# Up-projection of the second and third MLP with high and low activations side by side in one 512-column operand

### Which function is being tuned?

```python
def sq_relu_mlp(h, w1, w2):            # h 256 x 1024, w1 1024 x 4096, w2 4096 x 1024
    return jnp.square(jax.nn.relu(h @ w1)) @ w2
# second block
f = jnp.square(jax.nn.relu(u @ w_up[l])) @ w_down[l]
```

### What was edited?

In m1 and m2 (not m0), the high and low parts of the activations lie side by side in one tile, and the high weights multiply both in one matmul of 512 columns; the low weights multiply the high part alone, added to the first half of the bank. Each group of 128 features has a bank of its own, whose two halves are added when it is emptied: ScalarE copies the second half out, VectorE adds the first, and then come ReLU, square and the two parts as before.

```diff
--- before.py
+++ after.py
@@ -277,8 +277,8 @@
         lows = [mem.take(f"low{i}", SLOT, dtype=F32R) for i in range(2)]
         n_hl = KT * L2 + KT * SEQ
         split_at = (mem.at, mem.at + n_hl)
-        act_high = mem.take("act_high", n_hl, dtype=F32R)
-        act_low = mem.take("act_low", n_hl, dtype=F32R)
+        act_both = mem.take("act_both", 2, n_hl, dtype=F32R)
+        act_high, act_low = act_both[:, 0, :], act_both[:, 1, :]
         x_tok = mem.take("x_tok", QT, D)
         lam = mem.take("lam", 4 * 64)
         lam_p = mem.take("lam_p", 2 * 64)
@@ -296,6 +296,7 @@
                          for t in (act_high, act_low))
 
         hH, hL = x_split = halves(0, KT, SEQ)
+        h_both = act_both[:, :, 0:KT * SEQ].rearrange("p s (a b) -> p s a b", a=KT)
         oH, oL = halves(KT * L2, KT, SEQ)
         uH, uL = oH, oL
 
@@ -1449,16 +1450,36 @@
         def u_group(step):
             return slice(None), slice(step % US * KW, step % US * KW + KW)
 
+        def beside_each(tag):
+            return tag != "m0"
+
+        def both_product(e, w, c0, b):
+            for k in range(KT):
+                hi = lambda: e.matmul(b[:, :], w[0][:, k, c0:c0 + P], h_both[:, :, k, :], start=k == 0, stop=k == KT - 1)
+                lo = lambda: e.matmul(b[:, 0:SEQ], w[1][:, k, c0:c0 + P], hH[:, k, :], start=False, stop=False)
+                if k < KT - 1:
+                    hi()
+                    lo()
+            lo()
+            return hi()
+
         def mlp_tensor(e, tag, base, between, beside={}):
 
             u_of = lambda i: [(uH[:, i % US * KW + k, :], uL[:, i % US * KW + k, :]) for k in range(KW)]
             for step in range(N_UP + LAG):
                 if step < N_UP:
                     c = up_at(base, step)
-                    b = ps.take(e, ("up", tag, step), act, "relu", tag, step)
-                    e.wait_ge(*low_made(c))
-                    for i in range(KW):
-                        m = feature_product3(e, weights(c), i * P, x_split, ALL, b[:, i * SEQ:(i + 1) * SEQ])
+                    if beside_each(tag):
+                        for i in range(KW):
+                            ps.take(e, ("up", tag, step, i), vec, "sum", tag, step)
+                        e.wait_ge(*low_made(c))
+                        for i in range(KW):
+                            m = both_product(e, weights(c), i * P, ps.of(("up", tag, step, i)))
+                    else:
+                        b = ps.take(e, ("up", tag, step), act, "relu", tag, step)
+                        e.wait_ge(*low_made(c))
+                        for i in range(KW):
+                            m = feature_product3(e, weights(c), i * P, x_split, ALL, b[:, i * SEQ:(i + 1) * SEQ])
                     m.then_inc(*pe.up("used", c))
                     pe.also("up", tag, step)
                 i = step - LAG
@@ -1484,10 +1505,20 @@
                 if step < N_UP:
                     r_, grp = tmp[:, step % 2, :], u_group(step)
                     round_weights(e, up_at(base, step) + 3)
-                    e.wait_ge(*pe.at("up", tag, step))
-                    if step >= 2:
-                        e.wait_ge(*vec.at("u", tag, step - 2))
-                    e.activation(r_, ps.of(("up", tag, step))[:, :], ACT.Relu).then_inc(*act.up("relu", tag, step))
+                    if beside_each(tag):
+                        e.wait_ge(*pe.at("up", tag, step))
+                        if step >= 2:
+                            e.wait_ge(*vec.at("u", tag, step - 2))
+                        for i in range(KW):
+                            c = e.activation(r_[:, i * SEQ:(i + 1) * SEQ], ps.of(("up", tag, step, i))[:, SEQ:2 * SEQ], ACT.Copy)
+                            c.then_inc(*(act.up("part", tag, step) if i == KW - 1 else act.up()))
+                        e.wait_ge(*vec.at("sum", tag, step))
+                        e.activation(r_, r_, ACT.Relu).then_inc(*act.up())
+                    else:
+                        e.wait_ge(*pe.at("up", tag, step))
+                        if step >= 2:
+                            e.wait_ge(*vec.at("u", tag, step - 2))
+                        e.activation(r_, ps.of(("up", tag, step))[:, :], ACT.Relu).then_inc(*act.up("relu", tag, step))
                     e.wait_ge(*act.now())
                     e.activation(r_, r_, ACT.Square).then_inc(*act.up())
                     if step >= US:
@@ -1506,6 +1537,12 @@
                 if step < N_UP:
                     grp = u_group(step)
                     lower_weights(e, up_at(base, step) + 3)
+                    if beside_each(tag):
+                        e.wait_ge(*act.at("part", tag, step))
+                        for i in range(KW):
+                            r_ = tmp[:, step % 2, i * SEQ:(i + 1) * SEQ]
+                            c = e.scalar_tensor_tensor(r_, ps.of(("up", tag, step, i))[:, 0:SEQ], 0.0, r_, ALU.add, ALU.add)
+                            c.then_inc(*(vec.up("sum", tag, step) if i == KW - 1 else vec.up()))
                     e.wait_ge(*act.at("u", tag, step))
                     e.tensor_tensor(uL[grp], tmp[:, step % 2, :].rearrange("p (a b) -> p a b", a=KW),
                                     uH[grp].bitcast(F32), ALU.subtract).then_inc(*vec.up("u", tag, step))
```

### Where does the old version spend its time?

How to read it: one execution, slowest core, us unless ns; L and a number is a source line. 1 busy time by engine, 2 the same in 40 slices (tenths; PEclk the granted TensorE clock), 3 DMA queues, 4 the chain that set the end, 5 groups by cost and what they waited for, 6 DMA issues and landing times.

```text
span 1272.4 us, 20650 instructions
## 1 busy us (share of the span) xinstructions
PE 1166.0 (92%) x8535; PEld 1031.1 (81%) x8535; DVE 805.5 (63%) x1288; ACT 613.3 (48%) x1097; POOL 64.1 (5%) x93
## 2 busy tenths in 40 slices
PE   1878999999999999989999999998489998999997
PEld 1766967788989989978999988998377887999996
DVE  7575584579989777667756446666764546544443
ACT  0431354564344445666454554546462425555453
POOL 0011044400000000000000000110000000000000
PEclk9989899999999999999999999998678999999999
DMA  9888611439999836442785653260000024465540
GB/s 352 286 278 293 242 34 36 131 117 335 358 346 346 295 113 206 152 133 83 269 274 185 230 174 93 67 232 1 1 2 19 2 99 151 166 198 180 185 165 33
DMA packets 138493, 218.31 MB, mean 172 GB/s; under 512 B 7056, under 2 KB 95504, under 8 KB 138144
## 3 DMA queue, kind: packets, MB, share of 16 engines
q1 hardware_dynamic: 138400, 217.00, 50.7%
HBM read 215.93 MB, written 1.05 MB: 171 GB/s over the span
## 4 chain that ended last, share of the span: by engine, by line
PE 73%; DVE 15%; ACT 7%; DMA 2%; issue 2%; POOL 1%; SPq 0%; DVEq 0%; ACTq 0%
PE bank L476 18%; PE bank L478 18%; PE bank L477 18%; DVE ada_acc L545 2%; DVE cT L2050 2%; ACT high L464 1%; DVE low L470 1%; PE bank L501 1%; DMA ring<-ada_w 1%; DMA ring<-ev_w_in 1%; PE bank L2203 1%; PE bank L2191 1%; DVE act_low L1355 1%; PE bank L2205 1%; PE bank L558 1%
## 5 line engine op out<-in xcount | busy, mean ns | idle before, releaser
L470 DVE TENSOR_TENSOR low<-ring,high 128x2048 fp32r<-128x2048 f32 (+1 forms) x139 | 317.6, 2288 | 255.3 <-ACT high L464 255.1
L464 ACT ACTIVATE high<-ring 128x2048 fp32r<-128x2048 f32 (+1 forms) x139 | 264.6, 1906 | 260.0 <-PE bank L478 173.3
L476 PE MATMUL bank<-act_high,high 128*128 128x256 f32 (+1 forms) x1112 | 320.6, 288 | 6.0 <-DVE act_low L1355 6.0
L478 PE MATMUL bank<-act_high,low 128*128 128x256 f32 (+1 forms) x1112 | 315.5, 284 | 0.0
L477 PE MATMUL bank<-act_low,high 128*128 128x256 f32 (+1 forms) x1112 | 315.3, 284 | 0.0
L476 PE MATMUL bank<-high,act_high 128*128 128x512 f32 (+1 forms) x632 | 233.8, 370 | 4.3 <-DVE act_low L2718 1.8
L477 PE MATMUL bank<-low,act_high 128*128 128x512 f32 (+1 forms) x632 | 231.2, 366 | 0.0
L478 PE MATMUL bank<-high,act_low 128*128 128x512 f32 (+1 forms) x632 | 231.2, 366 | 0.0
L476 PEld LDWEIGHTS bank<-act_high,high 128*128 128x128 f32 x1112 | 213.0, 192 | 11.2 <-DVE act_low L1355 6.8
L477 PEld LDWEIGHTS bank<-act_low,high 128*128 128x128 f32 x1112 | 213.1, 192 | 2.7 <-issue 1.7
L478 PEld LDWEIGHTS bank<-act_high,low 128*128 128x128 f32 x1112 | 213.0, 192 | 0.0
(11 more groups left out here) (480 smaller groups left out, 1449.6 us busy)
## 6 DMA issues: line engine op xcount, KB each, us to landing
ring<-mlp_w SPq DMA_DIRECT2D x64, 1024.0 KB, 6.4
ring<-ada_w SPq DMA_DIRECT2D x48, 1024.0 KB, 7.3
ring<-w_up SPq DMA_DIRECT2D x16, 1024.0 KB, 5.7
ring<-w_down SPq DMA_DIRECT2D x16, 1024.0 KB, 4.9
ring<-od_w_in SPq DMA_DIRECT2D x12, 1024.0 KB, 5.2
ring<-w_in SPq DMA_DIRECT2D x11, 1024.0 KB, 5.9
ring<-ev_w_in SPq DMA_DIRECT2D x8, 1024.0 KB, 7.2
ring<-ev_w_out SPq DMA_DIRECT2D x4, 1024.0 KB, 8.0
```

The lines of the kernel that those rows point to most:

```text
L464: e.activation(weights(c)[0], in_ring(("w", c)), ACT.Copy).then_inc(*act.up("high", c))
L470: e.tensor_tensor(low, in_ring(("w", c)), high.bitcast(F32), ALU.subtract).then_inc(*vec.up("low", c))
L476: e.matmul(out_, ah, bh, start=start, stop=False)
L478: return e.matmul(out_, al, bh, start=False, stop=stop)
```

### What were the times without the change?

| | |
|---|---|
| median of 3 runs (lowest to highest) | 1277.22 us (1270.58 to 1293.27) |
| the profiled execution, its time / its span | 1274.15 us / 1272.4 us |
| busy share PE / PEld / DVE / ACT | 92% / 81% / 63% / 48% |
| matmuls of 256 columns, activations moving (L476 to L478), in each line | x1016, mean 283 to 288 ns |
| matmuls of 512 columns, weights moving, in each line | x480, mean 391 to 395 ns |
| rounding of a weight chunk, ScalarE (L464) / difference, VectorE (L470) | mean 1906 / 2288 ns |
| emptying of an up step: ReLU, square, high part (ScalarE), low part (VectorE) | 0.58, 0.63, 0.64, 0.68 us |
| 50 us of m1 (650 to 700), busy PE / DVE / ACT, granted clock | 50.00 / 27.76 / 23.48 us, 1.00 |
| 50 us of m2 (1150 to 1200), busy PE / DVE / ACT, granted clock | 50.00 / 23.39 / 25.48 us, 1.00 |

### Faster or slower?

The kernel now needs 1.3% more time.

The changed kernel takes 1296.5 us in the median of 6 runs (1290.4 to 1314.4); the median of six runs of the kernel before is 1283.72 (1270.58 to 1293.27). The ratio of the two is 1.0133, 95% interval 1.0082 to 1.0184, so the change made the kernel 1.3% slower, about 17 us. Single runs of these two kernels fall in one of two groups some 15 us apart (before, over all 25 runs: 1271 to 1279 and 1287 to 1295; changed: 1290 to 1298 and 1313 to 1314), of which the ratio takes the fast runs alone, and in the profiles that difference lies between the last two MLPs, where nothing was changed (301 us, or 316 to 318 with TensorE longer at its lower clock).

The account below looks back on a forecast made before the run. TensorE was taken as the limit in the MLPs. Saving 4 us, adding 5 at the second MLP's start and 5 at both ends gave +6, less absorption about +4: 1281 us predicted, range 1269 to 1293.

Parts of the forecast that it names:

- The saving: Per contraction tile in both MLPs, three matmuls (0.359 us) become two (0.351 us): 0.008 us saved, about 4 us over 512 tiles.
- The pause ahead of both tails: At each MLP's end, the last low activations come at 775.8 while down-projection work ends at 773.4: 2.4 us each, 5 together.
- estimate of the adds: Before both tails, VectorE's added adds, behind the weight difference, were estimated to take 0.8 us.
- The pauses at the start of the second MLP: Up-projections wait for banks emptied after VectorE's weight difference, delayed by modulation products: about 2.5 us in each of two steps, 5 us.
- the step that in the middle of an MLP the later emptying is hidden: In the middle of an MLP, the lag of two steps hides the added copies, adds and later bank emptying.
- The last step: The sum of +6 us, less what the middle of the MLPs absorbs, becomes about +4 us.
- The way in which the forecast would have been much too low: Banks come late in every step, 1 us in each of 32; with the other terms the time is about 1313 us.
- That it stays within 2%: The whole kernel's time changes by no more than 2% either way: 92% chance.

### Why was the prediction wrong?

The main cause of the 1.3% is that TensorE, which never paused in these two MLPs before, now waits for the other engines, whose work comes late because a bank's emptying needs one more pass on each and stands behind a weight chunk, and because a step that takes two banks meets one that a side task still holds. The pauses are 12.9 us in the second MLP and 2.4 us in the third, and its clock is halved for 17 and 3.4 us with them. With the emptying put ahead of the weight chunk's rounding and difference on both engines, and the copies of the meta tokens' features one step earlier, the same work took 0.996 times the kernel before instead of 1.0133.

- The saving, about 4 us for turning three matmuls into two of the same 768 columns, was right. The forecast took it from the distances between matmul starts, 0.359 us for three of 256 columns against 0.351 for one of 512 and one of 256. With three matmuls of 256 put back, and all else as changed, the third MLP took 1.96 us longer and the second 1.9: 3.9 us. That is 7.7 ns for each matmul left out (1.96 us over 256). TensorE's busy times at the full clock say 3.1 us: 182.48 and 179.71 us before, 181.12 and 177.97 in the kernel with the two edits named above. The durations of single matmuls (0.28 and 0.40 us) would have promised 0.16 us per contraction tile, 82 us in all; they overlap and are no prices. The Trainium skill, "TensorE: Matmul & The Clock Gate", section "Wait — 56ns, not 53.3ns?", has a fixed cost per matmul of about 2.5 ns at the full clock; the direction agrees, the 7.7 ns here is larger.
- The pause ahead of both tails (the last two down-projection steps, for which the last low activations come late) was right: forecast 2.4 us each, measured 2.39 and 2.37. Its estimate of the adds, 0.8 us, was measured at 0.75.
- The pauses at the start of the second MLP were right in size, 5 us forecast, 4.06 + 0.78 + 0.98 = 5.8 measured, but the reason was only partly right. Only 1.8 us are waits for a bank. The forecast had them all as such, in two steps of 2.5 us. The 4.06 us are a wait for the modulation sums: VectorE begins these products 20.5 us after the MLP's first matmul instead of 16.8 (618.62 - 598.17, 618.50 - 601.73), since the low parts of the two steps ahead of them came 2.6 and 3.7 us later.
- What failed first is the step that in the middle of an MLP the later emptying is hidden, because a down-projection follows its up-projection two steps later. The lag hides it for the activations, not for the banks. Four banks rotate. With one a step, the two banks that hold the meta tokens' features (a side task beside this MLP) from step 13 on were not those of steps 14 and 15; with two a step, step 15 needs just these two, which ScalarE empties at the end of the step before, behind everything else: 4.66 us. The forecast had this wait at nothing. With only these copies moved one step earlier the wait was gone, and the second MLP took 194.54 us instead of 200.35.
- What failed second is that a pause was counted at its own length, the clock at nothing. The granted clock fell to 0.50 after TensorE had stood for 2.4 us (620.8 to 623.15) and for 3.2 us (766.7 to 769.92), and stayed there for 10.2 and 6.8 us. TensorE worked 7.79 + 5.39 us in them, so by half of that 6.6 us were lost, and 1.6 us (half of 3.20) in the third MLP with its pause of 2.37 us; the like pause ahead of the second MLP's tail was not followed by such a stretch. That the matmul engine scales its power with use, and wants matmuls back to back, stands in the Trainium skill, "Perfetto Trace Analysis", section "Matmul Optimizations"; this case agrees: in the kernel with the emptying first and the meta tokens' copies a step earlier, whose longest pause inside an MLP is 1.39 us, the clock was 1.00 in the second and the third MLP.
- The last step, taking 6 us down to 4 because the middle would absorb some, had no row behind it.
- The way in which the forecast would have been much too low, banks that come 1 us late in each of 32 steps, didn't happen: three of the 32 up-projections waited for a bank.

The sum with what was left out: 12.9 + 6.6 - 1.9 = 17.6 us in the second MLP (measured 17.9), 2.4 + 1.6 - 2.0 = 2.0 us in the third (measured 2.2). The busy time of TensorE says the same without the halving: its matmuls in the second MLP took 187.48 us, and 181.12 in the kernel that hardly pauses, so the clock cost 6.4 us there, and 1.5 in the third (179.49 and 177.97). The profiled runs differ by 16.2 because 3.6 us fell the other way ahead of the second MLP, where the program is the same. The forecast was 4 us over a median of 1277 from three runs; the median is 1296.5, above the range of 1269 to 1293. That the kernel before has a median of 1283.72 over six runs makes part of this distance; the change itself, 17 us by the ratio and 20 us by the two stages, is four to five times the forecast 4. That it stays within 2% was given 92%, and came so.

The rival reason, that VectorE and ScalarE have too much to do, doesn't hold: their busy time in the second MLP rose by 12 and 9 us (106.01 to 118.04, 92.95 to 102.09), and it was the same (117.78 and 102.48) in the kernel that had lost nothing.

### What carries over to other kernels?

Where TensorE is the limit and never pauses, a change on it is worth the distance between matmul starts. Every pause that it brings costs its length and perhaps more by the clock: here 15.2 us of pauses cost about 8 us more. Before a change takes more banks or more passes per emptying, follow each bank of the rotation to whoever empties it last, the small side tasks too, and put the emptying ahead of long work that nobody waits for yet. A round trip between two engines that work in order costs what stands ahead of it in both queues: here 0.6 and 0.75 us of copies and adds made the chain from the start of the rounding to the low activations 2.85 us longer (4.83 to 7.68), and with the emptying put first the second MLP won 12.2 us and the third 3.8.

### What did the runs show of the hardware that was not expected?

Pauses of 4.06 and 4.66 us brought 10.2 and 6.8 us at half the granted clock; with the emptying put first, one of 3.42 us brought 3.4. In the kernel with three matmuls put back, one of 3.75 us brought 6.8 and one of 4.67 us only 3.4. The pause of 2.4 us ahead of the second MLP's tail brought 3.4 us in the kernel with the copies a step earlier, and nothing in the changed one; pauses of 0.54, 1.45 and 1.39 us brought nothing. The clock fell during the pause or, with those of 3.42 and 2.38 us, 1.1 and 0.4 us after TensorE had begun again. So what a pause costs by the clock isn't read from its length alone. An operand of 512 columns in two blocks of 256 that lie apart in SBUF streams like a plain one: 0.23 us from its start to the next matmul's, the same as for a down-projection's matmul (0.232 us before).
